# A mixture-of-experts stage on Trainium2: scattering an item's result with two fp32r products, and the gate put on as the result leaves PSUM

**Trace summary.** The page is one execution under the profiler, slowest core; times in us unless marked ns, Lnnn a source line. Parts: engine busy times, 40 slices in busy tenths (PEclk is TensorE's granted clock), DMA queues, the critical chain, the costliest instruction groups (busy, mean ns, idle before and its releaser), DMA issues. The chain is left out here.

```text
span 2886.1 us, 45796 instructions
## 1 busy us (share of the span) xinstructions
PE 2782.4 (96%) x17584; PEld 2338.4 (81%) x17584; DVE 2136.4 (74%) x3158; ACT 1569.9 (54%) x2445; POOL 21.6 (1%) x22
## 2 busy tenths in 40 slices
PE   8989999988999999999999999999999999999998
PEld 7847889855877877787778888988888888988887
DVE  7557766546898898889876776666777876676776
ACT  6245346235777777777776344554434434455533
POOL 0100000100000000000000000000000000000000
PEclk9999999999999999999999999999999999999999
DMA  6434443205898898879884556335454556245451
GB/s 257 134 117 175 176 160 118 89 1 225 308 377 327 332 365 333 343 315 377 328 347 149 189 183 201 112 140 190 161 190 160 192 201 201 84 163 184 167 194 40
DMA packets 102354, 599.01 MB, mean 208 GB/s; under 512 B 23214, under 2 KB 28846, under 8 KB 33084
## 3 DMA queue, kind: packets, MB, share of 16 engines
q1 hardware_dynamic: 102204, 596.93, 54.6%
HBM read 593.98 MB, written 6.12 MB: 208 GB/s over the span
## 5 line engine op out<-in xcount | busy, mean ns | idle before, releaser
L2443 DVE TENSOR_TENSOR expert_w_low<-weight_ring,expert_w_high 128x1024 fp32r<-128x1024 f32 x528 | 630.8, 1223 | 61.8 <-ACT expert_w_high L2389 51.3
L2389 ACT ACTIVATE expert_w_high<-weight_ring 128x1024 fp32r<-128x1024 f32 x528 | 555.0, 1059 | 102.3 <-PE psum L2321 54.8
L741 PE MATMUL psum<-hnT_parts,weight_high 128*128 128x512 f32 x1680 | 598.3, 397 | 0.0
L743 PE MATMUL psum<-hnT_parts,weight_low 128*128 128x256 f32 x1680 | 472.2, 281 | 0.0
L795 DVE TENSOR_TENSOR weight_low<-weight_ring,weight_high 128x1024 fp32r<-128x1024 f32 x330 | 385.3, 1219 | 7.1 <-ACT weight_high L789 7.1
L741 PEld LDWEIGHTS psum<-hnT_parts,weight_high 128*128 128x128 f32 x1680 | 315.7, 188 | 76.0
L789 ACT ACTIVATE weight_high<-weight_ring 128x1024 fp32r<-128x1024 f32 x330 | 326.5, 1049 | 8.0 <-PE psum L760 6.0
L808 ACT ACTIVATE gate_act<-gate_sum 128x256 f32<-128x256 f32 x110 | 46.1, 419 | 515.3 <-DVE gate_sum L858 515.2
L743 PEld LDWEIGHTS psum<-hnT_parts,weight_low 128*128 128x128 f32 x1680 | 315.4, 188 | 3.9
L2321 PE MATMUL psum<-expert_w_high,expert_x_high 128*128 128x512 f32 x704 | 288.1, 409 | 2.4 <-DVE expert_x_low L2462 2.0
L2901 PE MATMUL psum<-hnT_parts,slab_high 128*128 128x256 f32 x1440 | 277.4, 288 | 0.0
(11 more groups left out here) (419 smaller groups left out, 4899.2 us busy)
## 6 DMA issues: line engine op xcount, KB each, us to landing
weight_ring<-in_moe_w SPq DMA_DIRECT2D x264, 1024.0 KB, 7.0
weight_ring<-in_w_in SPq DMA_DIRECT2D x52, 1024.0 KB, 5.5
weight_ring<-in_ffn_w_gate SPq DMA_DIRECT2D x44, 1024.0 KB, 4.8
weight_ring<-in_ffn_w_up SPq DMA_DIRECT2D x44, 1024.0 KB, 6.5
weight_ring<-in_ffn_w_down SPq DMA_DIRECT2D x44, 1024.0 KB, 4.8
weight_ring<-in_ffn_w SPq DMA_DIRECT2D x33, 1024.0 KB, 4.8
weight_ring<-in_w_gate SPq DMA_DIRECT2D x24, 1024.0 KB, 4.8
weight_ring<-in_w_branch SPq DMA_DIRECT2D x24, 512.0 KB, 3.5
```

Of the source, the lines that this page charges most:

```text
L741: nc.tensor.matmul(out, hi[:, kt, :], hn[2][:, kt, :, :], start=(kt == 0), stop=(kt == KT - 1), skip_group_check=True)
L743: last = nc.tensor.matmul(out[:, 0:SEQ], lo[:, kt, :], hn[0][:, kt, :], start=False, stop=(kt == KT - 1), skip_group_check=True)
L2389: nc.scalar.activation(part(0, k, half), raw(c, k, half), ACT.Copy).then_inc(high[k].sem, 1)
L2443: nc.vector.tensor_tensor(part(1, k, half), raw(c, k, half), as_f(part(0, k, half)), ALU.subtract).then_inc(low[k].sem, 1)
```

**Starting point.**

- runs of the kernel: 2883.67, 2892.75, 2892.82 us (median 2892.75)
- profiled execution, first to last instruction (span): 2886.1 us
- its own time apart from the span: not given; the span lies between the runs
- granted TensorE clock, mean over the span: 0.988
- the 8 items and the last scattering: about 694 to 1517 us of the span
- start of ACT's copy of y (L2408), first and last of the 8: 701.0 and 1409.4 us: (1409.4 - 701.0) / 7 = 101.2 us from item to item

**Computes.**

```python
def moe_swiglu(x, router_w, router_b, w1, w3, w2):
    logits = (x @ router_w + router_b).astype(jnp.float32)
    top_v, top_i = lax.top_k(logits, TOP_K)
    top_p = jax.nn.softmax(top_v, axis=-1)
    gate = jnp.sum(jax.nn.one_hot(top_i, N_EXPERTS, dtype=jnp.float32) * top_p[..., None], axis=-2)
    gate = gate.astype(x.dtype)
    out = jnp.zeros_like(x)
    for e in range(N_EXPERTS):
        out = out + gate[..., e:e + 1] * swiglu(x, w1[e], w3[e], w2[e])
    return out
```

**Change tried.** The gate moves from `backT` to the result. DVE (no longer ACT) now takes the turned `weighed` out of bank 7 in chunk 7: the sum over the 256 tokens gives `slot_gate`, one gate for each slot, and a comparison with zero gives `backT` as a matrix of zeros and ones in fp32r. As the item's result leaves PSUM, ACT multiplies it by `slot_gate` and rounds it to `y_high`; a new DVE instruction (`low_y`) makes the rest, `y_low`. It stands in DVE's program between chunk 0's `lo` of `UP_B` and of `W2`. Each of the four products of the scattering becomes two fp32r matmuls, with `y_high` and `y_low`. PE's waits for `y_out` (in `down(0)` and `scatter`) become waits for `y_low`.

```diff
                 def scatter(i):
-                    t.wait_ge(M.y_out.sem, i + 1)
+                    t.wait_ge(M.y_low.sem, i + 1)
                     t.wait_ge(M.back_out.sem, i + 1)
                     for n in range(4):
                         blk, half = divmod(n, 2)
                         if n == 3:
                             t.wait_ge(M.added.sem, i * 4 + 1)
-                        nc.tensor.matmul(K.bank[ADD_BANKS[n]][:, :], backT[:, blk, :], y[:, half * 512:(half + 1) * 512],
-                                         start=True, stop=True).then_inc(M.scattered.sem, 1)
+                        cols = slice(half * 512, (half + 1) * 512)
+                        nc.tensor.matmul(K.bank[ADD_BANKS[n]][:, :], backT[:, blk, :], y_high[:, cols], start=True, stop=False)
+                        nc.tensor.matmul(K.bank[ADD_BANKS[n]][:, :], backT[:, blk, :], y_low[:, cols],
+                                         start=False, stop=True).then_inc(M.scattered.sem, 1)
...
-                    nc.scalar.activation(y[:, :], K.psum[:, 0:DM], ACT.Copy).then_inc(M.y_out.sem, 1)
+                    nc.scalar.activation(y_high[:, :], K.psum[:, 0:DM], ACT.Copy, scale=slot_gate[:, 0:1]).then_inc(M.y_out.sem, 1)
...
-                        if c == 6:
-
-                            a.wait_ge(M.back_turned.sem, i + 1)
-                            nc.scalar.activation(backT[:, :, :], BACK[:, 0:2 * P].rearrange("p (b t) -> p b t", t=P),
-                                                 ACT.Copy).then_inc(M.back_out.sem, 1)
...
+                def turned_back(i):
+                    v.wait_ge(M.back_turned.sem, i + 1)
+                    nc.vector.tensor_reduce(slot_gate[:, :], BACK[:, 0:2 * P], AX.X, ALU.add)
+                    nc.vector.tensor_scalar(backT[:, :, :], BACK[:, 0:2 * P].rearrange("p (b t) -> p b t", t=P), 0.0, None,
+                                            ALU.is_gt).then_inc(M.back_out.sem, 1)
+
+                def low_y(i):
+                    v.wait_ge(M.back_out.sem, i + 1)
+                    v.wait_ge(M.y_out.sem, i + 1)
+                    nc.vector.scalar_tensor_tensor(y_low[:, :], K.psum[:, 0:DM], slot_gate[:, 0:1], as_f(y_high[:, :]),
+                                                   ALU.mult, ALU.subtract).then_inc(M.y_low.sem, 1)
...
-                    for k in (UP_B, W2):
-                        for half in range(2):
-                            lo(0, k, half, i)
+                    for half in range(2):
+                        lo(0, UP_B, half, i)
+                    low_y(i)
+                    for half in range(2):
+                        lo(0, W2, half, i)
...
+                        if c == 7:
+                            turned_back(i)
                     turned(LAST, i)
+                low_y(items)
                 add(items)
```

More of the change, by code:

```diff
@@ L2060, in __init__ @@
         self.y_out, self.scattered, self.added = sig("y_out"), sig("scattered"), sig("added")
+        self.y_low = sig("y_low")
         self.back_turned, self.back_out = sig("back_turned"), sig("back_out")
@@ L2084, in moe_stage @@
         table = K.tmp(ctx, "item_table", [1, 32], I32)
-        place, backT = K.tmp(ctx, "place", [P, NBLK, P]), K.tmp(ctx, "backT", [P, NBLK, P])
+        place, backT = K.tmp(ctx, "place", [P, NBLK, P]), K.tmp(ctx, "backT", [P, NBLK, P], F32R)
+        slot_gate = K.tmp(ctx, "slot_gate", [P, 1])
         def gather(kts):
@@ L2093, in gather, with moe_route @@
                     last.then_inc(K.moe.gathered.sem, 1)
-        moe_route(K, T, layer, rows, slot_of, gate_of, table, place, backT, gather, first_loads)
-        moe_experts(K, slot_of, gate_of, table, place, backT, gather)
-def moe_route(K, T, layer, rows, slot_of, gate_of, table, place, backT, gather, first_loads):
+        moe_route(K, T, layer, rows, slot_of, gate_of, table, place, backT, slot_gate, gather, first_loads)
+        moe_experts(K, slot_of, gate_of, table, place, backT, slot_gate, gather)
+def moe_route(K, T, layer, rows, slot_of, gate_of, table, place, backT, slot_gate, gather, first_loads):
     nc, M = K.nc, K.moe
@@ L2175, in _ @@
                 nc.vector.memset(counts[:, 3, :], 1.0)
-                nc.vector.memset(backT[:, :, :], 0.0).then_inc(M.back_out.sem, 1)
+                nc.vector.memset(slot_gate[:, :], 0.0)
+                nc.vector.memset(as_f(backT[:, :, :]), 0.0).then_inc(M.back_out.sem, 1)
                 v.wait_ge(*act("root"))
@@ L2243, in moe_route, with moe_experts @@
     K.bias_in.advance(1)
-def moe_experts(K, slot_of, gate_of, table, place, backT, gather):
+def moe_experts(K, slot_of, gate_of, table, place, backT, slot_gate, gather):
     nc, arg, W, M = K.nc, K.arg, K.weights, K.moe
@@ L2266, in moe_experts @@
         hid_parts = [sb(n, [P, 256], F32R) for n in ("expert_hid_high", "expert_hid_low")]
-        y = sb("expert_y", [P, DM])
+        y_high, y_low = (sb(n, [P, DM], F32R) for n in ("expert_y_high", "expert_y_low"))
         count_at = table[0:1, 2 * MAX_ITEMS:2 * MAX_ITEMS + 1]
```

**Outcome.** The edit hardly moved the run time (+0.29%).

Over nine runs each, the changed kernel takes 2898.54 us (median; 2894.05 to 2900.47) and the kernel before 2888.26 (2883.67 to 2892.82). The ratio is 1.0029, 95% interval 1.0018 to 1.0039: slower by 0.3%. The profiled execution's span is 2892.3 us (its own time 2894.11), against 2886.1.

The account below looks back on a forecast made before the run. It took PE to follow DVE, whose order of work makes PE wait in every item; 8 x (0.95 - 0.40) + 0.8 = +5.2 us on 2892.75 gave 2898 us, range 2886 to 2907.

Parts of the forecast that it names:

- The time: The whole changed kernel: 2898 us, with a chance of 0.70 for the forecast.
- The base: The kernel before: a median of 2892.75 us, to which the forecast difference of +5.2 us was added.
- PE follows DVE: From an item's start to its adds, DVE's lost time is PE's: 0.95 us lost, 0.40 gained at the fourth product.
- The first rival: Whole kernel: PE is the bound and the saving of 14.4 us counts in full, 2878 us; chance 0.10.
- The sum of the items: Over the 8 items: 8 x (0.95 - 0.40) us, each item 0.55 us longer.
- The last scattering: Behind the last item, where nothing covers `low_y`: last square 0.2 to 1.0 us late, 0.8 taken.
- `turned_back`: In chunk 7, a reduction and a comparison: 0.8 us of DVE's time under 1.27 us of cover, costing nothing.
- +3.4: Lower bound of the whole difference: 8 x (0.8 - 0.40) + 0.2 us; the upper bound was +9.
- The second rival: In the items, PE's longer standstills at chunk 1 and the scattering let the clock fall: 2911 or 2912 us; chance 0.07.
- The clock falls: Sign of being wrong: the granted clock was to stay at 1.00 throughout the items.
- the row at 1516 us: Evidence against the clock's fall: behind the last item PE is idle from 1515.4 into 1517, and the clock stays at 1.00.

Follow-up runs that it names:

- e3: The kernel before with DVE's first add moved ahead of chunk 1's two `lo` of `W2`: 2881.88 us, ratio to the kernel before 0.9977.
- e4: The changed kernel with DVE's first add moved ahead of chunk 1's two `lo` of `W2`: 2880.64 us, ratio to the kernel before 0.9969.
- e12: The changed kernel run once more, with nothing altered: 2899.87 us, ratio to the kernel before 1.0033.
- e1: The changed kernel without `low_y` and its four products: items took 101.98 us.
- e8: The changed kernel without `low_y` and its products, with four unread f32 products on PE ahead of the wait for the first add: items 100.55 to 100.61 us.
- e5: The changed kernel with six unread products on PE ahead of the last scattering: 2896.83 us, ratio to the kernel before 1.0019.
- e9: The changed kernel with six unread products on PE ahead of the last scattering and six behind it: 2893.70 us, ratio to the kernel before 1.0011.
- e2: The changed kernel with `low_y` moved to the end of chunk 0: items took 102.0 us, and 103.5 in three of the eight.
- e6: The changed kernel with DVE's order mended in three places (`low_y` later, chunk 0's `hid_low` and the first add earlier): 2878.72 us, ratio to the kernel before 0.996.

**Why the prediction was right, and where it was off.**

*The time* (2898 us) was met by luck: two errors cancel. The difference was forecast as +5.2; by the ratio it is 8.4 us (5.2 to 11.3). The base was the median of three runs, 2892.75, where nine give 2888.26.

*PE follows DVE* was right. `low_y` took 1.276 us for 1.28, chunk 1 came 0.95 later for 0.95, the fourth product stood 3.22 us behind `down(0)` for 3.22 and took 0.56 for 0.57. e3 and e4 show the cause by taking it away: with the add first, items 2 to 8 came at 100.41 and 99.85 for 100.6 and 99.9. The first rival (2878) fell with the changed kernel itself: 11.4 us less of busy PE and none of it in the span.

*The sum of the items* was somewhat high: 8 x 0.55 = 4.4 against 3.38. The first item grew by 0.21 only, as DVE stood idle there for 0.37 us at this place and not 0.18, and the others by 0.45, since a tenth of a microsecond is regained in the chunks that follow. *The last scattering* was put at 0.8 and took 0.52: its squares came 0.62 us apart, not 0.86, until the clock fell; in e12, where it fell later, it took 0.37. *`turned_back`* cost nothing, as forecast: no wait of PE stands for it. In the forecast's bounds, +3.4 gives 2896, not 2895, and the 0.3 in the upper one is not derived; nothing hangs on either.

*The second rival's place was wrong.* The clock didn't fall in the items, as I held, at pauses of 1.65 us. It fell in or behind the last scattering, where the pause ahead grew from 1.1 to 2.6 us and the one behind, after shorter products, from 1.8 to 2.1 (e12), a term for which I had counted the pause and not what follows it. "The clock falls" was one of the prediction's own signs of being wrong; it came, outside the items. With the 1.8 us of the sixteen products, 3.9 + 1.8 = 5.7 us are shown of the 8.4, inside the interval of the difference; the other 2.7 are not located. I had read the row at 1516 us as a sign that pauses there are harmless; it spoke for 1.8 us behind a dense scattering, not for 2.6 ahead of one or 2.1 behind it. The Trainium skill (TensorE: Matmul & The Clock Gate, section "HAM oscillation — how this bites in real kernels") describes a kernel, with longer waits than those here, in which the wait behind every tile lets the clock fall again. e1's seven items show the same with pauses of 2.3 to 2.4 us: each lost 1.5 to 1.8 us, and e8 got them back.

The two profiled executions differ by 6.2 us, and not by 5.7, because of falls at other places. At 1560 us the changed kernel loses 3.0 more, on eighteen products behind a pause that both kernels have. A row each of the kernel before, of the changed kernel, and of e3, which lacks the change:

```profile
1553.89 4.12 PE L283 MATMUL psum<-shape_consts 128*128 128x256 f32 x18 [2.63 <-PEq L2534]
1559.62 7.16 PE L283 MATMUL psum<-shape_consts 128*128 128x256 f32 x18 [2.63 <-PEq L2551]
1548.79 5.78 PE L283 MATMUL psum<-shape_consts 128*128 128x256 f32 x18 [2.63 <-PEq L2536]
```

So that fall doesn't need the change, as e3 has it too; whether the change makes it more frequent is open. In the rest of the program the profile of the kernel before loses 2.6 us more than that of the changed one.

**What to carry to other kernels.**

Before an instruction is made cheaper, see what the next one waits for: here three of four products ran ahead of a wait that another engine's program order had set, and moving one add was worth more (0.80 us an item, 101.21 to 100.41) than the cheaper products behind it (0.56). Work that is moved to an engine without idle time, ahead of what others wait for, costs its full duration. And a pause of TensorE can have a second price behind it, here 1.5 to 3.0 us each time that the clock fell; where a change lengthens one, count it as a risk.

**What the runs showed of the hardware that was not expected.**

Between dense matmuls of one kind, the clock fell more often behind longer pauses: of 1.6 to 1.7 us in none of 32 items (the changed kernel, e5, e9, e12), of 2.0 in three of 8 (e2), of 2.3 to 2.4 in seven of 8 (e1), each time for 1.5 to 1.8 us of an item. The length alone doesn't decide: e1's first item kept the clock behind 2.33 us and its second lost it behind 2.37, and e6 kept it around the last scattering, with pauses of 2.59 and 2.10 us, where e12 lost it with the same two. And the time of a run goes with the mean granted clock: over the 17 runs of the kernel before beside e1 to e4, by a straight line through them, it falls by 2.4 us for each 0.001 (0.986: 2893.76; 0.990: 2885.33).
